# Eight slice buffers for x, and two weight tiles projected slice by slice

## What was changed

Every slice of x has a buffer and a semaphore of its own, so that a load of x waits for nothing. The first key tile and now the first value tile too are multiplied two slices at a time behind the gates. The second weight tile is loaded earlier, the constants later. `x_hi` moves from GpSimd to ScalarE. `vf`, `f_in` and `t_buf` now lie where x lay, `kf7` and `qf` where the squares lay (the first `kf7` waits for the squares of the memory tokens), and the squares of the output norms get two separate places. The estimates in `make_order` change, and with them the order of the steps. `nth("onorm", which)` in place of a fixed index lets the two output norms come in either order.

```diff
     for q in range(4):
         for k in (2 * q, 2 * q + 1):
             main += [(("gate", k), piece, [])]
-        main += [(("proj", "gk", 0, h, q), piece, []) for h in range(2)]
-    for m in STREAM[1:]:
+        for m in STREAM[:2]:
+            main += [(("proj", *m, h, q), piece, []) for h in range(2)]
+    for m in STREAM[2:]:
...
     one = [("Q", 1.46), ("L", 1.)]
-    loads = [(("xload", k), 0, one) for k in range(KT)]
-    loads[1:1] = [(("wload", 0), 0, one)]
-    loads[4:4] = [(("cload",), 0, [("Q", 2.), ("L", 1.)])]
-    stream("load_x", loads + [(("wload", t), 0, one) for t in range(1, len(STREAM))], False)
+    first = [("Q", 2.4), ("L", 1.)]
+    loads = [(("xload", k), 0, first) for k in range(KT)]
+    loads[2:2] = [(("wload", 1), 0, first)]
+    loads[1:1] = [(("wload", 0), 0, first)]
+    loads[7:7] = [(("cload",), 0, [("Q", 3.3), ("L", 1.)])]
+    stream("load_x", loads + [(("wload", t), 0, one) for t in range(2, len(STREAM))], False)
     stream("split", [(("split", n), 0, [("G", 1.), ("G", 2.3)]) for n in range(len(SPLIT))], False)
-    stream("x", [(("x", k), 0, [("G", 1.1), ("D", 1.2)]) for k in range(KT)], False)
-    stream("xa", [(("xa", k), 0, [("A", .3), ("A", .95)]) for k in range(KT)], False)
-    stream("acc", [(("acc", 1), 0, [("D", 1.14)]), (("prep",), 0, [("D", 1.4)])]
-           + [(("acc", k), 0, [("D", 1.14)]) for k in range(2, KT)], False)
+    stream("x", [(("x", k), 0, [("A", 1.05), ("D", 1.28)]) for k in range(KT)], False)
+    stream("xa", [(("xa", k), 0, [("A", .4), ("A", 1.05)]) for k in range(KT)], False)
+    stream("acc", [(("acc", k), 0, [("D", 1.22)]) for k in range(1, KT)], False)
+    stream("prep", [(("prep",), 0, [("D", 1.8)])], False)
...
-        if k >= 3:
-            after(("xload", k), ("x", k - 3), ("xa", k - 3))
...
-        x_loaded = [ctx.enter_context(nc.semaphore(f"x_loaded{i}")) for i in range(3)]
+        x_loaded = [ctx.enter_context(nc.semaphore(f"x_loaded{k}")) for k in range(KT)]
...
-        vf = msb("vf", [P, S])
         g_in = msb("g_in", [P, CONV - 1 + S])
-        f_in = msb("f_in", [P, S])
-        t_buf = msb("t_buf", [P, S])
...
-        qf = msb("qf", [P, GH, P])
         qin = msb("qin", [P, GH, QW])
         q_tmp = msb("q_tmp", [P, HALF])
+
+        x_sq = sb("x_sq", [P, 2, S], F32, first)
+        first.close()
+        qf = msb("qf", [P, GH, P])
         kf7 = msb("kf7", [P, GH, P])
...
-        x_raw = sb("x_raw", [P, 3, S], F32, first)
-        x_sq = sb("x_sq", [P, 2, S], F32, first)
+        x_raw = sb("x_raw", [P, KT, S], F32, first)
         first.close()
+        vf = msb("vf", [P, S])
+        f_in = msb("f_in", [P, S])
+        t_buf = msb("t_buf", [P, S])
...
+        on_squares = probs[:, 0:HALF], q_tmp[:, :]
...
             def load_x(k):
-
-                if k >= 3:
-                    sp.wait_ge(sem["x_lo_done"], k - 2)
-                    sp.wait_ge(sem["x_own_done"], k - 2)
-                    sp.wait_ge(sem["x_squared"], k - 2)
-                sp.dma_start(x_raw[:, k % 3, :], xt[k]).then_inc(x_loaded[k % 3], 16)
+                sp.dma_start(x_raw[:, k, :], xt[k]).then_inc(x_loaded[k], 16)
 
...
                 load_x(k)
-                if k == 0:
-                    load_w(0)
-                if k == 2:
+                if k < 2:
+                    load_w(k)
+                if k == 4:
                     sp.dma_start(cst[:, :], consts).then_inc(sem["consts_loaded"], 16)
-            for t in range(1, WSLOTS):
+            for t in range(2, WSLOTS):
                 load_w(t)
...
-            def x(k):
-                pool.wait_ge(x_loaded[k % 3], 16 * (k // 3 + 1))
-                pool.nop(nofuse=True)
-                nc.gpsimd.tensor_scalar(x_hi[:, k, :], x_raw[:, k % 3, :], vec[:, V_MIX + k:V_MIX + k + 1], 1.0,
-                                        ALU.mult, ALU.mult).then_inc(sem["x_hi_done"], 1)
-
...
             def kf7_(g):
 
+                if g == 0:
+                    pool.wait_ge(sem["mem_squared"], MT)
...
+            def x(k):
+                act.wait_ge(x_loaded[k], 16)
+                go(x_hi[:, k, :], x_raw[:, k, :], ACT.Copy, scale=vec[:, V_MIX + k:V_MIX + k + 1]).then_inc(sem["x_hi_done"], 1)
+
             def xa(k):
-                slot = x_raw[:, k % 3, :]
-                act.wait_ge(x_loaded[k % 3], 16 * (k // 3 + 1))
+                slot = x_raw[:, k, :]
+                act.wait_ge(x_loaded[k], 16)
...
             def x(k):
-                dve.wait_ge(x_loaded[k % 3], 16 * (k // 3 + 1))
+                dve.wait_ge(x_loaded[k], 16)
                 dve.wait_ge(sem["x_hi_done"], k + 1)
-                stt(x_lo[:, k, :], x_raw[:, k % 3, :], vec[:, V_MIX + k:V_MIX + k + 1], x_hi[:, k, :].bitcast(F32),
+                stt(x_lo[:, k, :], x_raw[:, k, :], vec[:, V_MIX + k:V_MIX + k + 1], x_hi[:, k, :].bitcast(F32),
...
-                go(probs[:, halves[i]], mixed[:, halves[i]], ACT.Square).then_inc(sem["on_sq"], 1)
+                go(on_squares[i], mixed[:, halves[i]], ACT.Square).then_inc(sem["on_sq"], 1)
                 heads, width = ((FH, FD), (GH, GD))[i]
-                rsqrt(*(o_sc[:, 3 * i + j, 0:heads] for j in range(3)), 1.0 / width, "on_ss", "on_ln", "on_r", i + 1)
+                rsqrt(*(o_sc[:, 3 * i + j, 0:heads] for j in range(3)), 1.0 / width, "on_ss", "on_ln", "on_r", nth("onorm", which))
 
```

More of the change, by code:

```diff
@@ L112, in silu_steps @@
             (("ssig", *key), 0, [("A", .55)]), (("smul", *key), 0, [("D", .6)])]
-RANK = {n: i for i, n in enumerate("""negs ff q norm fv load fk attout split parts conv gdnout acc out gates z woutf scan unit tail
+RANK = {n: i for i, n in enumerate("""negs ff q norm fv load fk attout split parts conv gdnout acc prep out gates z woutf scan unit tail
 xa x fq load_x att mem main""".split())}
@@ L776, in negs @@
                 pool.wait_ge(sem["negs_step"], i)
-                for kind, done in (("x", "x_hi_done"), ("split", "w_split"), ("kf7", "kf7_done")):
+                for kind, done in (("split", "w_split"), ("kf7", "kf7_done")):
                     count = sum(s[0] == kind for s in ORDER[:POS[here[0]]])
@@ L796, in part @@
                                             ).then_inc(sem["hi_by_pool"], 1)
-            follow({"x": x, "split": split_w, "kf7": kf7_, "negs": negs, "part": part})
+            follow({"split": split_w, "kf7": kf7_, "negs": negs, "part": part})
         @block.tensor
@@ L1056, in mixT_ @@
             def mixT_(i):
-                pe.wait_ge(sem["on_done"], i + 1)
+                pe.wait_ge(sem["on_done"], nth("onorm", "fg"[i]))
                 turn4(("mixT", i), bank(bank_of(("mixT", i))), lambda c: mixed[:, HALF * i + P * c:HALF * i + P * (c + 1)])
@@ L1446, in ffT @@
                 nc.scalar.copy(hT_hi[:, f % 2, :], bank("U%d" % (f % 2))).then_inc(sem["hT_hi_done"], 1)
-            follow({"xa": xa, "mt": mt_, "mr": mr, "rbc": rbc, "rows_a": rows_a, "cum": cum, "sexp": sexp, "ssig": ssig, "k_t": k_t,
+            follow({"x": x, "xa": xa, "mt": mt_, "mr": mr, "rbc": rbc, "rows_a": rows_a, "cum": cum, "sexp": sexp, "ssig": ssig, "k_t": k_t,
                     "k_e": k_e, "dec": dec, "tt": tt, "B": B, "vnew": vnew, "q_t": q_t, "q_dec": q_dec,
@@ L1732, in onorm @@
                 gain = vec[:, (V_FO, V_GON)[i]:(V_FO, V_GON)[i] + width]
-                dve.wait_ge(sem["on_sq"], i + 1)
-                nc.vector.tensor_reduce(o_sc[:, 3 * i, 0:heads], by_width(probs[:, halves[i]], width), AX.X, ALU.add
+                n = nth("onorm", which)
+                dve.wait_ge(sem["on_sq"], n)
+                nc.vector.tensor_reduce(o_sc[:, 3 * i, 0:heads], by_width(on_squares[i], width), AX.X, ALU.add
                                         ).then_inc(sem["on_ss"], 1)
-                dve.wait_ge(sem["on_r"], i + 1)
+                dve.wait_ge(sem["on_r"], n)
                 tt_(o, o, bc(o_sc[:, 3 * i + 2, 0:heads], width), ALU.mult).then_inc(sem["on_scaled"], 1)
-                dve.wait_ge(sem["on_scaled"], i + 1)
+                dve.wait_ge(sem["on_scaled"], n)
                 tt_(o, o, rep(gain, heads), ALU.mult).then_inc(sem["on_gained" if i else "on_done"], 1)
```

## The computation

```python
h = rms_norm(x, norm_mix_g)                 # scale by 1/rms of each token
proj = h @ w_in                             # fox q|k|v, f; gdn q|k|v, b, a, z
o_a = forgetting_attention(rms_norm(fq), rms_norm(fk), fv, fox_f + fox_f_bias)
q, k, v = split(silu(causal_depthwise_conv(gdn_qkv)))
o_b = gated_delta_rule(l2_norm(q), l2_norm(k), v, g, beta)
o_b = rms_norm(o_b) * silu(gdn_z)
x = x + concat([rms_norm(o_a), o_b]) @ w_out
...                                         # cross-attention to 256 memory tokens
x = x + square(relu(rms_norm(x) @ w_mlp1)) @ w_mlp2
```

## Baseline

| what | value |
|---|---|
| three runs | 655.68, 651.78, 657.12 us (median 655.68) |
| profiled execution, own time | 653.0 us, the span of its slowest core, core 2; the three runs above stand beside it |
| spans of the 8 cores | 640.8 to 653.0 us |
| mean granted TensorE clock, core 2 | 0.975 of full speed |
| busy on core 2 | TensorE 596.3, VectorE 391.9, ScalarE 221.2, GpSimd 142.9 us |
| loads | x slice and weight tile 512 KB each, constants 708 KB |

### One profiled run, no edit

How to read it: one execution, slowest core, us unless ns; L and a number is a source line. 1 busy time by engine, 2 the same in 40 slices (tenths; PEclk the granted TensorE clock), 3 DMA queues, 4 the chain that set the end, 5 groups by cost and what they waited for, 6 DMA issues and landing times.

```text
span 653.0 us, 8371 instructions; the slowest of 8 cores (640.8 to 653.0 us)
## 1 busy us (share of the span) xinstructions
PE 596.3 (91%) x3294; PEld 474.2 (73%) x3302; DVE 391.9 (60%) x562; ACT 221.2 (34%) x443; POOL 142.9 (22%) x89
## 2 busy tenths in 40 slices
PE   1869798999999999999999999998999878899986
PEld 0527687888888888887998889878654446677765
DVE  4765768665565463566566643453342346998995
ACT  3126341341422533224243321232421434543430
POOL 5530424520220022021200200200000004446662
PEclk9979899899999999999999999997999988999999
DMA  7331500000120001010101200209909957899600
GB/s 220 96 133 69 162 32 33 2 33 2 32 65 1 2 33 66 1 33 32 33 1 33 81 19 1 96 2 278 334 0 321 334 245 246 297 325 306 243 0 33
DMA packets 9783, 69.80 MB, mean 107 GB/s; under 512 B 1136, under 2 KB 1392, under 8 KB 6800
## 3 DMA queue, kind: packets, MB, share of 16 engines
q1 hardware_dynamic: 9744, 69.26, 31.4%
HBM read 68.73 MB, written 0.52 MB: 106 GB/s over the span
## 4 chain that ended last, share of the span: by engine, by line
PE 77%; DVE 13%; DMA 4%; issue 2%; POOL 2%; ACT 1%; SPq 0%; DVEq 0%; POOLq 0%; ACTq 0%
PE ps L842 25%; PE ps L813 15%; DVE part_lo L1810 8%; PE ps L1143 6%; PE ps L807 6%; PE ps L1048 4%; DMA x_raw<-xt 3%; PE ps L1023 2%; PE ps L1007 2%; PE ps L863 2%; PE ps L1035 2%; PE ps L1067 2%; PE ps L901 1%; PE ps L944 1%; PE ps L857 1%
## 5 line engine op out<-in xcount | busy, mean ns | idle before, releaser
L842 PE MATMUL ps<-x_hi,w_hi 128*128 128x512 f32 x256 | 110.9, 433 | 2.9 <-POOL w_lo L759 2.9
L1810 DVE TENSOR_TENSOR part_lo<-block,part_hi 128x1024 fp32r<-128x1024 f32 x64 | 94.9, 1534 | 16.3 <-ACT part_hi L1427 9.6
L842 PE MATMUL ps<-x_hi,w_lo 128*128 128x512 f32 x256 | 102.0, 399 | 0.0
L842 PE MATMUL ps<-x_lo,w_hi 128*128 128x512 f32 x256 | 101.6, 397 | 0.0
L795 POOL TENSOR_SCALAR part_hi<-block 128x1024 fp32r<-128x1024 f32 x32 | 55.7, 1763 | 166.3 <-PE ps L1133 128.0
L757 POOL TENSOR_SCALAR w_hi<-wraw 128x1024 fp32r<-128x1024 f32 x16 | 18.2, 1140 | 275.7 <-DMA wraw<-wstream 144.0
L842 PEld LDWEIGHTS ps<-x_hi,w_hi 128*128 128x128 f32 x256 | 49.4, 193 | 11.2 <-POOL w_lo L759 3.1
L842 PEld LDWEIGHTS ps<-x_hi,w_lo 128*128 128x128 f32 x256 | 48.9, 191 | 11.2
L842 PEld LDWEIGHTS ps<-x_lo,w_hi 128*128 128x128 f32 x256 | 49.4, 193 | 7.7 <-issue 0.5
L1171 ACT COPY tmT<-ps 128x512 f32<-128x512 f32 x40 | 23.4, 584 | 92.0 <-PE ps L807 91.8
L813 PEld LDWEIGHTS ps<-lt_t,tmT 128*128 128x128 f32 x384 | 47.4, 192 | 4.6 <-DVE lt_t L1626 2.6
(11 more groups left out here) (275 smaller groups left out, 1081.4 us busy)
## 6 DMA issues: line engine op xcount, KB each, us to landing
block<-wblocks SPq DMA_DIRECT2D x22, 2048.0 KB, 10.4
wraw<-wstream SPq DMA_DIRECT2D x28, 512.0 KB, 3.4
x_raw<-xt SPq DMA_DIRECT2D x8, 512.0 KB, 5.4
x_sq<-memtok SPq DMA_DIRECT2D x2, 512.0 KB, 6.7
memT<-memx SPq DMA_DIRECT2D x1, 1024.0 KB, 7.1
cst<-consts SPq DMA_DIRECT2D x1, 708.0 KB, 11.9
x_own<-x_mine SPq DMA_DIRECT2D x1, 512.0 KB, 10.9
out<-sq_t SPq DMA_DIRECT2D x2, 256.0 KB, 2.0
```

The source lines that it names most:

```text
L842: op = mm(bank(bank_of(last)), w[:, k, :], r[:, k, halves[h]], start=(k == 0 and a == 0), stop=(k == KT - 1 and a == 2))
L1810: tt_(part_lo[SLOT[B_FF + n // QUARTERS]][:, n % QUARTERS, :], raw_part(n), part_hi[:, n % HI_SLOTS, :].bitcast(F32), ALU.subtract).then_i ...
```

## Forecast, written ahead of the run

TensorE was taken to bound the kernel, except the first 64 us, bound by x. Start 18 us earlier, less 2 us for the next key tile: 655.7 - 16 = 639.7 us; predicted 639.5 us, range 630 to 650.

## Measured

The edit cost 5.2% of the run time.

The kernel with the change took 690.79 us, median of 5 runs, beside 657.12 us before, also of 5 runs. Each kernel had one execution in the chip's slower state (717.72 and 696.85 us); the ratios and intervals in this text leave such executions out, which makes it 1.0524 times as long, 95% interval 1.0475 to 1.0572. The profiled execution itself took 690.79 us, its slowest core (core 3) has a span of 688.9 us. The change makes the kernel slower by 5.2%, some 34 us.

A forecast was written before the change was run, and what follows sets the result against it.

The forecast's parts named there:

- x bounds the first 64 us, and eight buffers remove the waits for them: Start of the kernel: three recycled buffers delay x, gate matmuls wait 20.1 us for x_lo; the change removes the recycling waits.
- Gates and both first tiles end near 46 us instead of 64.4: Start of the kernel: gates, first keys and first values done near 46 us instead of 64.4, 18 us earlier.
- the sum: Gates and first tiles: 144 matmuls x 0.234 us = 33.7 us, first projections held until about 14 to 18 us.
- The rest is TensorE bound and moves up: Everything after the first tiles: moves up by 16 us, from 655.7 to 639.7 us.
- four banks wait for VectorE, about 662 us: Keys and values await evacuations and convolutions; late triangular solves stall TensorE 20 to 25 us; no separate chance, slower overall 0.06.
- The next key tile sees a slightly longer gap, 2 us: Key tile after the first tiles: weight buffers come free late and together, lengthening its 3.11 us load wait; 2 us taken back.

## Looking back

### Why the prediction was wrong

**The main cause.** The kernel became slower because the change made `make_order` return another list of steps for the whole kernel, and each engine follows that list. The rest of the change is a gain: with the new buffers, `x_hi` on ScalarE, the new order of the loads and the whole old list the kernel took 647.56 us, 0.9872 of the time before. With the new list it took 690.79 us, 1.0524 of it. That is 6.5% of 656 us, about 43 us, for the order of the same 957 steps.

**Where the 43 us lie.** Kernels that follow the new list up to some step, and the old one behind it, split the loss. The shares are differences of the ratios to before, times 656 us.

| what follows the new list | time, us | ratio | share, us |
|---|---|---|---|
| nothing (the old list throughout) | 647.56 | 0.9872 | |
| the steps through the first value tile | 648.43 | 0.9896 | +1.6 |
| through the last value tile of the forgetting attention, but with the query steps `fq 0` and `gq 0` behind the gate rows | 655.00 | 0.9998 | +6.7 |
| through the last value tile of the forgetting attention | 662.15 | 1.0093 | +6.2 |
| through the output projection | 672.97 | 1.0271 | +11.7 |
| all | 690.79 | 1.0524 | +16.6 |

The intervals are 0.3 to 0.5% wide on each side, so each share is uncertain by 3 to 5 us, and the first one cannot be told from nothing.

**"x bounds the first 64 us, and eight buffers remove the waits for them": right.** TensorE's wait for `x_lo` fell from 20.1 to 14.8 us, and between 40 and 48 us it is busy 8.00 of 8 us at full clock where it was busy 4.16 us at 0.55.

**"Gates and both first tiles end near 46 us instead of 64.4": right in kind, too large.** They ended at 53.3 us. The matmuls took nearly what the sum gave them: from the first projection at 20.2 us to 53.3 us it is 33.1 us, for 136 matmuls (the 48 of the gates less the 12 of the first two, the 96 of the two tiles and four of the norm), and 136 times the 0.234 us of the sum are 31.8. What was mis-sized in the main was the start, which the prediction put at 14 to 18 us because of the weight splits. The first split was done at 14.4 us, but ahead of the first projection stands the second gate product, and that waited for the second `x_lo`. ScalarE works each slice as own tokens, squares and cut, and VectorE adds squares before it makes that `x_lo`, which ends at 17.4 us. This chain of waits of the kernel after shows it:

```profile
11.72 0.40 ACT xg_own L1179
12.12 0.96 ACT x_sq L1184
...
13.10 1.06 DVE tmT L1491
...
15.38 2.06 DVE x_lo L1483
...
17.48 2.74 PE ps L823 x6
```

**"The rest is TensorE bound and moves up": this step failed.** It took the rest of the program for unchanged. The diff changed estimates (`first`, the 1.05 and 1.28 us of `x`, a `prep` of its own, the list of loads), and a greedy list maker turns a small shift at the start into other choices to the end; that cost the 43 us above. Where the rest did keep the old order, the step held: with the new list only up to the first value tile, or with the old list throughout, the 10 to 11 us gained there were still 11 us at the first MLP matmul (525.9 and 526.2 us against 537.3), and the median of the eight cores' spans fell from 647.3 to 636.5 and 637.0 us. The slowest core, which makes the time, fell less: 1.0 and 1.3%, 7 to 8 us, not 16. Why it kept less was not looked into. That 647.56 and 648.43 us lie in the predicted range of 630 to 650 us does not bear out its sum, as they hold about half of the forecast gain.

**What the other choices did.** Three of them were found in the traces. First, two small query steps came ahead of the gate rows. VectorE stood 4.8 us for the second one's matmuls, and the gate rows then fell beside GpSimd's split of a weight tile, which held VectorE for another 2 us. The turn of the logits came 6.4 us later (67.6 against 61.2 us with only these two steps moved), and the run took 6.2 us longer. Second, TensorE met the first memory product ahead of the last attention heads. Its block had not landed (3.2 us of waiting), the last scores came 14.1 us late and the turn of the attention output 22.6 us late; putting the order between the last projection and the output projection back gave 11.7 us. That this was done by these very steps was read from the traces and not tried alone. Third, behind the output projection the memory products and six MLP parts stood ahead of the steps of the cross-attention on TensorE, ScalarE and VectorE. x was there at 517.2 us; its squares started on ScalarE at 529.24, and `cq`, the query product of the cross-attention, at 532.1, as it waited for the scaled and turned x (`xgT`) that VectorE made behind the last two parts. With the order behind the output projection put back the kernel took 672.97 instead of 690.79 us. Moving only the memory products back, with the six parts left ahead of the norm, gave 686.55 us: most of this share needs the parts on ScalarE and VectorE moved too. Moving the parts alone was not tried.

The Trainium skill, page "PSUM — Partial Sum Buffer", section "Engine vs sequencer instructions", says that the queues of ScalarE, VectorE and GpSimd are strict first in, first out. By that rule the trace agrees: ScalarE started the squares 12 us after x was there, when the casts and the evacuation listed ahead were done.

**Why it compounds.** Once the cross-attention has nothing between its steps, TensorE idles in it (4.5 us before `cq`, 3.5 before its turn, 4.8 before that of the probabilities), and the granted clock falls: it is 0.82 from 520 to 540 us and 0.71 from 540 to 560 us, in the main a mean of stretches at 2.4 GHz and at the lower level of 1.2 GHz. `cq` took 10.05 us there and 6.87 us before; the two products of `wco`, its output projection, took 9.66 and 7.15 us.

**The strongest other side, "four banks wait for VectorE, about 662 us": the wrong mechanism.** A stall of 9.7 us stood where that sentence put one, in front of the logits. It came from an order and not from a backlog, since VectorE idled 4.83 us just ahead of the gate rows, for matmuls of a query step. With the two query steps moved, a stall of 3.5 us was left ahead of the logits, and 6.2 us of the loss were gone.

**"The next key tile sees a slightly longer gap, 2 us": no.** It started at 76.1 us, before at 76.3, and TensorE did not wait for its weights. With the turn of the logits at 59.5 us it started at 67.8 us; there five of the eight cores waited 2.1 to 2.9 us for its split, less than the 2.9 to 3.5 us before. The logits set its start, not its load.

**The middle stays partly open.** Between the turn of the logits and the last projection the new order costs 6.7 us even with the two query steps moved. Most of it is lost early: with the two query steps moved the second gdn key tile starts at 80.3 us and the second gdn value tile at 139.8; with the old order from the first value tile on they start at 79.4 and 131.2 us. In the kernel after TensorE waits for VectorE and ScalarE in the first triangular solves (5.6 us between 86 and 150 us, 2.9 us before), and the granted clock from 100 to 150 us is 0.90, before 0.97. Which steps do it was not tried.

### What to carry to other kernels

Where one function lays out the order of all engines, a change to its estimates or streams is a change to the whole program: print both lists, compare them up to the end, and cost the places where a step that waits for a load or for another engine now stands ahead of a chain. Keep the order of what the change doesn't touch (here the old list with the new buffers took 647.6 us, where the recomputed one took 690.8). To find where a list loses, follow the new one up to a step and the old one behind it; three such cuts and one moved pair of steps divided the loss into stretches here, though only in some of them were the steps at fault found.

### What the runs showed of the hardware

- One operation of VectorE on 16 partitions by 1024 took 2.71 us in the kernel after and 0.742 us before, in the same place. Here are the operation and GpSimd's split of a weight tile beside it; then the operation before. The last two rows are core 0 of the same execution of the kernel after, where GpSimd's operation (64.20 to 66.54 us) fell on the operation ahead of this one:

```profile
64.61 2.71 DVE L1516 TENSOR_SCALAR probs<-probs,rows 16x1024 f32<-16x1024 f32 x1
```

```profile
63.45 3.32 POOL L758 TENSOR_TENSOR w_lo<-wraw,w_hi 128x1024 fp32r<-128x1024 f32 x1
```

```profile
L1517 DVE TENSOR_SCALAR probs<-probs,rows x1: 742/742/742, 62.6 to 62.6; 16x1024 f32<-16x1024 f32 x1
```

```profile
64.28 3.33 DVE L1513 SCALAR_TENSOR_TENSOR probs<-probs,v_tok 16x1024 f32<-16x1024 f32 x1 [2.69 <-ACT v_tok L1214]
67.65 0.74 DVE L1516 TENSOR_SCALAR probs<-probs,rows 16x1024 f32<-16x1024 f32 x1
```

It started at 64.61 us, while GpSimd's operation ran until 66.77 us, and ended 0.55 us after that. On cores 0 and 5 GpSimd had ended first, and it took 0.74 us; there the operation ahead of it (L1513) took 3.33 and 3.22 us, against 1.21 us on core 3. So each core lost about 2 us, on whichever of the two operations met GpSimd's. The Trainium skill, page "SBUF — State Buffer", section "SBUF: two separate sides", calls the port pair that VectorE and GpSimd share an exclusive lock, held for a whole instruction, where the other one blocks. The trace fits this, with 2 us of standing still. In the run with the two query steps moved the gate rows come before GpSimd's split, and the operation took 0.74 us on all eight cores.
- Short stalls cost more than their length. After the 9.7 us wait for the logits the granted clock was 0.50 through the whole window from 64 to 72 us, though TensorE had work again from 67.4 us on. The 32 query matmuls (L858) that start at 70.01 us took 5.44 us, 0.170 us each; 16 of them right before the stall had taken 1.78 us, 0.111 each.
- In the kernel after the 32 matmuls of the output projection took 15.45 us without any wait, in a window with a clock of 0.87; before, they took 13.79 us (6.92 plus 6.87) at 1.00. The Trainium skill, page "TensorE: Matmul & The Clock Gate", part 1, names a limiter of the peak current that takes the whole die to 13/16 of the clock, 81.2%. The windows from 507 to 515 us show 0.81 on cores 2 and 3, which agrees with the figure, but 1.00 on cores 0 and 1 of the same die, which does not fit a whole die. On these two cores none of the 32 matmuls took over 0.593 us, where the median on core 3 was 0.698. What set it off was not tried.
